# Memory keys split into stages, a new order of feed-forward tiles, and memory heads one chunk earlier in the second mixer

## What was changed

The work on memory keys, until now a projection and then everything else in one call, is called in pieces: projection, scales (ScalarE's part of the norm), cast, and transposes. The keys of memory half 0 are transposed behind the second projection and the pooled-state transposes, those of half 1 behind the sampled input projection; in layer 1 the pieces lie on chunks 2 to 7 of tile 0. In each chunk the memory values go ahead of the head norm. The first feed-forward takes tiles 4 and 2, then 0, 1 and 3; tile 2's norm comes between the two halves of tile 3's output projection and tile 4's; the shared-key norm of tile 0 moves from unit 31 to unit 50 of the second pass. In the second mixer the memory scores and values come one chunk earlier, other banks serve chunks, scores and memory values, and VectorE's mask and forget sums leave the narrow slot for places of their own among the blocks.

```diff
-PASSES = ((0, (4, 0)), (0, (1, 2, 3)), (1, (0, 1, 2)), (1, (3, 4)))
+PASSES = ((0, (4, 2)), (0, (0, 1, 3)), (1, (0, 1, 2)), (1, (3, 4)))
...
-SCORE = ((1, 3), (2, 0))
+SCORE = ((0, 3), (1, 2))
 CHUNKS = (4, 5, 6, 7, 0, 1, 2, 3)
-IPB = {4: 0, 5: 1, 6: 2, 7: 3, 0: 0, 1: 1, 2: 0, 3: 1}
+IPB = {4: 0, 5: 3, 6: 1, 7: 2, 0: 5, 1: 1, 2: 2, 3: 5}
...
-    wS = [sb("wS0", [128, 8, 512], BF16, [place["xn0"]]), sb("wS1", [128, 8, 512], BF16, [place["Vr1"]]),
+    wS = [sb("wS0", [128, 8, 512], BF16, [place["xn2"]]), sb("wS1", [128, 8, 512], BF16, [place["Vr1"]]),
...
-    MEM1 = {4: ("project", 2), 5: ("keys", 2), 6: ("project", 3), 7: ("keys", 3)}
+    MEM1 = {2: (("project", 2),), 3: (("scales", 2),), 4: (("cast", 2), ("project", 3)), 5: (("keys", 2), ("scales", 3)),
+            6: (("cast", 3),), 7: (("keys", 3),)}
+    NEXT0 = (0, 1, 3)
...
-                bn, bd = B.take((2,) if l else (6,), kn), B.take(SIDE if l else (7,), kd)
+                bn, bd = B.take((0,) if l else (6,), kn), B.take(SIDE if l else (7,), kd)
...
         def sample_memory_values(n):
             if 0 <= n < STEPS0:
                 kn = ("mns", n)
-                bk = B.take(SHORT, kn)
+                bk = B.take(MOVED, kn)
...
         memory_project(0, 0)
         norm(("mix", 0, 4))
-        memory_keys(0, 0)
         memory_project(0, 1)
-        memory_keys(0, 1)
-
-        w.wait_ge(T.sem("w0in"), 32)
         for hb in range(2):
...
             tr.then_inc(*B.full(key))
+        memory_keys(0, 0)
+
+        w.wait_ge(T.sem("w0in"), 32)
...
         in_proj(0, 4, w0in)
+        memory_keys(0, 1)
         norm(("mix", 0, 0))
...
-        out_proj(0, 3)
+        out_proj(0, 3, range(4))
         out_proj(0, 4)
+        norm(("ffn", 0, 2))
         norm(("ffn", 0, 4))
-        norm(("ffn", 0, 0))
+        out_proj(0, 3, range(4, 8))
...
-            elif u == 31:
+            elif u == 50:
                 column_sums(0, ALL)
...
-                if g >= 4:
-                    mem_values(1, J, g - 4)
                 if 3 <= g < 7:
-                    mem_scores(1, J, g - 3)
+                    mem_values(1, J, g - 3)
+                if 2 <= g < 6:
+                    mem_scores(1, J, g - 2)
...
-        def memory_keys(k):
+        def memory_scales(k):
             l, mc = UNITS[k]
-            kt = ("mkt", l, mc)
             u = ("m", l, mc)
             w.wait_ge(*T.at("kss", u))
             e.activation(out=small[:, 4:8], in_=small[:, 0:4], func=AF.Ln, scale=1.0 / 128, bias=EPS).then_inc(*T.inc("kln", u))
             w.wait_ge(*T.at("kln", u))
             e.activation(out=small[:, 8:12], in_=small[:, 4:8], func=AF.Exp, scale=-0.5).then_inc(*T.inc("krs", u))
+
+        def memory_cast(k):
+            u = ("m",) + UNITS[k]
             w.wait_ge(*T.at("kn", u))
             if k:
                 w.wait_ge(*B.filled(("mkt",) + UNITS[k - 1]))
-            e.copy(out=kb16[:, :], in_=mout[("k", l, mc)][:, :]).then_inc(*T.inc("kb16", u))
+            e.copy(out=kb16[:, :], in_=mout[("k",) + UNITS[k]][:, :]).then_inc(*T.inc("kb16", u))
+
+        def memory_keys(k):
+            l, mc = UNITS[k]
+            kt = ("mkt", l, mc)
             w.wait_ge(*B.filled(kt))
             e.copy(out=mkT[l][:, :, mc * 128:(mc + 1) * 128], in_=B.tb(kt)[:, 0:512].rearrange("p (h m) -> p h m", h=4)).then_inc(*B.drain(kt))
...
-            elif u == 30:
-                squares(("kv", 0), B.filled(("ip", 1, 4, 3)))
-            elif u == 31:
+            elif u == 49:
+                squares(("kv", 0), B.filled(("gu", 0, 21, 0, 1)))
+            elif u == 50:
                 column_rstd(0)
...
-            step_mask(s - 2)
             step_scores(s - 1)
             step_output(s - 2)
-            step_forgets(s)
...
-        for g in range(4):
-            pool_mean(4, g)
-        for g in range(4):
-            e.tensor_copy(out=zst[:, g, :].rearrange("p (b j) -> p b j", b=BPC), in_=zes[:, g, :, 9:24]).then_inc(*T.inc("zst", g))
...
+                if i == 0 and g < 2:
+                    pool_mean(4, 2 * g)
+                    pool_mean(4, 2 * g + 1)
+                if i == 0 and g == 1:
+                    for g4 in range(4):
+                        e.tensor_copy(out=zst[:, g4, :].rearrange("p (b j) -> p b j", b=BPC), in_=zes[:, g4, :, 9:24]).then_inc(*T.inc("zst", g4))
...
-            elif u == 31:
+            elif u == 50:
                 scaled_rows(0)
...
                 if k % 4 == 1:
+                    step_mask(count["slot"] - 2)
                     step_bias(count["slot"])
+                if k % 4 == 2 and (J or k > 2):
+                    step_forgets(count["slot"] - 1)
```

More of the change, by code:

```diff
@@ L134 @@
 GROUPS = [(0, 4), (4, 4), (8, 4), (12, 4), (16, 4), (20, 2)]
-PASSES = ((0, (4, 0)), (0, (1, 2, 3)), (1, (0, 1, 2)), (1, (3, 4)))
-AT = ({4: 0, 0: 1}, {1: 1, 2: 2, 3: 3}, {0: 1, 1: 2, 2: 3}, {3: 1, 4: 0})
+PASSES = ((0, (4, 2)), (0, (0, 1, 3)), (1, (0, 1, 2)), (1, (3, 4)))
+AT = ({4: 0, 2: 1}, {0: 1, 1: 2, 3: 3}, {0: 1, 1: 2, 2: 3}, {3: 1, 4: 0})
 NBLK = 11
@@ L871, in pe @@
                 chunk0(i, c)
+                if 3 <= g < 7:
+                    mem_values(0, i, g - 3)
                 if 1 <= g <= 4:
@@ L875, in pe @@
                     sample_memory_values(s0 - 2)
+                if i < 3 and g < 2:
+                    load(LOADS[7 + 4 * i + 2 * g:9 + 4 * i + 2 * g], EXTRA)
                 if i and g < 2:
@@ L878, in pe @@
                     pooled(i - 1, 2 * g + 1, EXTRA)
-                if i < 3 and g < 2:
-                    load(LOADS[7 + 4 * i + 2 * g:9 + 4 * i + 2 * g], EXTRA)
-                if g == 2 and i == 0:
+                if g == 3 and i == 0:
                     for g4 in range(4):
                         pooled(4, g4, EXTRA)
-                if 3 <= g < 7:
-                    mem_values(0, i, g - 3)
                 if i and g in OUT0:
@@ L889, in pe @@
                     norm(("mix", 0, i + 1))
-                if i == 0 and g in MEM1:
-                    (memory_project if MEM1[g][0] == "project" else memory_keys)(*UNITS[MEM1[g][1]])
+                for what, k in MEM1.get(g, ()) if i == 0 else ():
+                    if what in ("project", "keys"):
+                        (memory_project if what == "project" else memory_keys)(*UNITS[k])
                 if 2 <= g < 6:
@@ L973, in next_norms @@
             if u in (2, 4, 6):
-                norm(("ffn", 0, u // 2))
+                norm(("ffn", 0, NEXT0[u // 2 - 1]))
         def sample_chain(u):
@@ L1290, in xn_free @@
             if l == 0:
-                return B.filled(("ip", 0, 3, CHUNKS[7])) if i in (2, 3) else B.filled(("op", 0, 4, 7))
+                return B.filled(("ip", 0, 3, CHUNKS[7])) if i in (2, 3) else B.filled(("op", 0, 4 if i == 4 else 3, 7))
             if i == 3:
@@ L1355, in act @@
         norm(("mix", 0, 4))
+        memory_scales(0)
+        memory_cast(0)
+        memory_project(1)
+        memory_scales(1)
         memory_keys(0)
-        memory_project(1)
-        memory_keys(1)
+        memory_cast(1)
         def pool_input(i, c):
@@ L1381, in act @@
             head_norm(0, 4, c)
+        memory_keys(1)
         norm(("mix", 0, 0))
@@ L1390, in act @@
                     pool_input(i, c)
+                if 3 <= g < 7:
+                    den(0, i, g - 3)
                 if 1 <= g <= 4:
                     head_rstd(0, i, CHUNKS[g - 1])
+                if i < 3 and g < 2:
+                    load(LOADS[7 + 4 * i + 2 * g:9 + 4 * i + 2 * g])
                 if i and g < 2:
@@ L1395, in act @@
                     pooled(i - 1, 2 * g + 1)
-                if i < 3 and g < 2:
-                    load(LOADS[7 + 4 * i + 2 * g:9 + 4 * i + 2 * g])
-                if g == 2 and i == 0:
+                if g == 3 and i == 0:
                     for g4 in range(4):
                         pooled(4, g4)
-                if 3 <= g < 7:
-                    den(0, i, g - 3)
                 if 2 <= g <= 4 and i < 3:
@@ L1406, in act @@
                     norm_rstd(("mix", 0, i + 1))
-                if i == 0 and g in MEM1:
-                    (memory_project if MEM1[g][0] == "project" else memory_keys)(MEM1[g][1])
+                for what, k in MEM1.get(g, ()) if i == 0 else ():
+                    {"project": memory_project, "scales": memory_scales, "cast": memory_cast, "keys": memory_keys}[what](k)
                 if g % 2:
@@ L1420, in act @@
         e.copy(out=stg_t(("psp",))[0:15, 0:512], in_=B.t(("zs", 2))[0:15, :]).then_inc(*B.drain(("zs", 2)))
+        norm(("ffn", 0, 2), xn_free(0, 2))
         norm(("ffn", 0, 4), xn_free(0, 4))
-        norm(("ffn", 0, 0), xn_free(0, 0))
         def copies(q):
@@ L1484, in next_norms @@
             if u in (1, 3, 5):
-                squares(("ffn", 0, u // 2 + 1), xn_free(0, u // 2 + 1))
+                squares(("ffn", 0, NEXT0[u // 2]), xn_free(0, NEXT0[u // 2]))
             elif u in (2, 4, 6):
-                norm_rstd(("ffn", 0, u // 2))
```

(29 more changed lines are left out.)

## What the kernel has to compute

```python
def memory_kv(mem, g_mem, w_mem_kv, g_mem_k):
    k, v = jnp.split(rmsnorm(mem, g_mem) @ w_mem_kv, 2, axis=-1)
    k = rmsnorm(k.reshape(B, M, MEM_HEADS, MEM_HEAD_DIM), g_mem_k)
    return k, v.reshape(B, M, MEM_HEADS, MEM_HEAD_DIM)

for l in range(2):
    z = rmsnorm(h, g_mix[l]) @ w_in[l]            # 1024 -> 512 token | 512 memory queries
    z_tok, z_mem = z[..., :512], z[..., 512:]
    if l == 0:
        tok, st = pool_mix(pool_prev[l], z_tok, w_pool[l], pool_scale[l])
    else:
        q = rmsnorm(z_tok.reshape(B, S, 8, 64), g_fox_q[0])
        tok = fox_attention(q, k_all, v_all, f_q, f_all, q_pos, k_pos)
    qm = rmsnorm(z_mem.reshape(B, S, 4, 128), g_mem_q[l])
    mo = mem_attention(qm, mem_k[l], mem_v[l])    # 256 memory rows
    h = h + jnp.concatenate([tok, mo], axis=-1) @ w_out[l]
    h = h + swiglu(rmsnorm(h, g_ffn[l]), w_gu[l], w_down[l])      # width 2816
    if l == 0:
        k_new, v_new, logf_new = shared_kv(h, g_kv, w_kv, g_fox_k, w_fg, b_fg)
```

## The kernel as it stood

| what | before |
|---|---|
| median of three runs | 2107.93 us |
| profiled execution | 2111.96 us |
| span of the slowest core in it | 2110.4 us (cores 2084.7 to 2110.4) |
| TensorE matmul busy | 1849.6 us, 88% |
| VectorE busy | 988.5 us, 47% |
| ScalarE busy | 857.9 us, 41% |
| GpSimd busy | 485.5 us, 23% |
| chain that ended last, TensorE's share | 73% |
| chain that ended last, VectorE's and ScalarE's shares | 9% and 7% |
| gate and up matmuls (L779) | 670.6 us |
| down matmuls (L795) | 339.2 us |
| mean granted clock of TensorE, by core | 0.938 to 0.944 |

### Its profile

One profiled execution on the slowest core, in us unless ns is written; L12 is line 12 of the kernel. 1 busy time (PEld: TensorE's weight loads), 2 busy tenths in 40 slices (PEclk: granted clock), 3 DMA queues, 4 the chain that ended last, 5 costly groups with the idle time before them and its releaser, 6 DMA issues.

```text
span 2110.4 us, 43919 instructions; the slowest of 8 cores (2084.7 to 2110.4 us)
## 1 busy us (share of the span) xinstructions
PE 1849.6 (88%) x15368; PEld 992.9 (47%) x15368; DVE 988.5 (47%) x2078; ACT 857.9 (41%) x1601; POOL 485.5 (23%) x532
## 2 busy tenths in 40 slices
PE   4567888899889999998978788888799999998998
PEld 2233434455445455454544445545444454544655
DVE  3444554644344455356644343423444543555544
ACT  2255442411324324423546667677543234222211
POOL 1121123011013223224431112223133232220110
PEclk8698998899989999998988898989999999999999
DMA  9733335897848767659772224465577877665992
GB/s 205 135 62 74 51 41 85 116 120 91 121 61 118 112 105 110 94 81 177 159 132 41 40 43 62 62 92 83 81 106 110 117 104 107 95 84 81 195 148 74
DMA packets 188172, 209.83 MB, mean 99 GB/s; under 512 B 13132, under 2 KB 125900, under 8 KB 187963
## 3 DMA queue, kind: packets, MB, share of 16 engines
q0 software_dynamic: 173152, 175.29, 59.5%
q1 hardware_dynamic: 14811, 31.74, 4.3%
HBM read 360.69 MB, written 20.51 MB: 181 GB/s over the span
## 4 chain that ended last, share of the span: by engine, by line
PE 73%; DVE 9%; ACT 7%; issue 6%; DMA 3%; ACTq 0%; DVEq 0%; POOL 0%; another core or an unknown queue 0%; SPq 0%; POOLq 0%
PE bank L779 30%; PE bank L795 14%; PE bank L694 3%; PE bank L1091 2%; PE bank L535 2%; DVE xn L1611 2%; PE bank L938 2%; PE bank L664 2%; PE bank L1024 2%; PE bank L757 2%; PE bank L1042 2%; DVE hT L1690 2%; ACT rstd L1191 2%; PE bank L1065 2%; PE bank L496 1%
## 5 line engine op out<-in xcount | busy, mean ns | idle before, releaser
L779 PE MATMUL bank<-xn,wgu 128*128 128x512 bf16 (+1 forms) x3520 | 670.6, 350 | 7.4 <-DVE xn L1611 4.1
L779 PEld LDWEIGHTS bank<-xn,wgu 128*128 128x128 bf16 x3520 | 312.6, 98 | 332.5 <-issue 21.4
L1690 DVE TENSOR_TENSOR hT<-bank,hT 128x512 f32<-128x512 f32 (+1 forms) x560 | 322.3, 606 | 131.4 <-PE bank L1091 64.4
L1822 DVE TENSOR_TENSOR aT<-bank,sg 128x512 bf16<-128x512 f32 (+1 forms) x220 | 133.8, 611 | 472.4 <-PE bank L779 261.8
L795 PE MATMUL bank<-aT,wdn 128*128 128x512 bf16 (+1 forms) x1760 | 339.2, 351 | 14.1 <-DVE hT L1690 12.0
L2310 POOL DMA_INDIRECT Vr<-cv,idx x128 | 124.8, 975 | 580.9 <-PE bank L694 281.9
L795 PEld LDWEIGHTS bank<-aT,wdn 128*128 128x128 bf16 x1760 | 156.3, 98 | 178.0 <-issue 25.3
L1311 ACT ACTIVATE sg<-bank 128x512 f32<-128x512 f32 (+1 forms) x220 | 116.3, 533 | 272.1 <-PE bank L779 267.4
L1547 ACT ACTIVATE PT<-bank,biasJ 128x512 bf16<-128x512 f32 (+3 forms) x320 | 179.1, 623 | 83.0 <-PE bank L1042 40.8
L2245 POOL DMA_DIRECT2D wgu<-w_gu x88 | 78.7, 901 | 362.6 <-PE bank L779 339.2
L1284 ACT ACT_TABLE_LOAD x55 | 70.6, 1283 | 172.2 <-DVE tmpS L1765 146.3
(11 more groups left out here) (281 smaller groups left out, 2193.8 us busy)
## 6 DMA issues: line engine op xcount, KB each, us to landing
wgu<-w_gu POOLq DMA_DIRECT2D x88, 512.0 KB, 11.5
wdn<-w_down POOLq DMA_DIRECT2D x20, 1024.0 KB
stg<-xp SPq DMA_DIRECT2D x16, 512.0 KB
y_p<-stg SPq DMA_DIRECT2D x16, 512.0 KB
wmkv<-w_mkv POOLq DMA_DIRECT2D x4, 1024.0 KB, 41.3
mks<-cmk POOLq DMA_DIRECT2D x16, 256.0 KB, 4.9
mvs<-cmv POOLq DMA_DIRECT2D x16, 256.0 KB, 4.4
Kr<-cmk POOLq DMA_DIRECT2D x16, 256.0 KB
```

The costliest lines, as they stand in the source:

```text
L779: mm = e.matmul(bk[:, 0:n], lhsT=WGU[l][s][:, kk, half, jj * 128:(jj + 1) * 128], rhs=xn[i][:, kk, :], start=kk == 0, stop=kk == 7)
L1690: e.tensor_tensor(out=hT[i][:, c, :], in0=B.t(key)[:, 0:n], in1=hT[i][:, c, :], op=ALU.add).then_inc(*B.drain(key))
L1822: e.tensor_tensor(out=aT[AT[p][i]][:, 2 * jb + jj, :], in0=B.t(key)[:, 0:n], in1=sg[SGS[(l, j, i)]][:, 0:n], op=ALU.mult).then_inc(*B.drai ...
```

## A guess before measuring

The prediction took TensorE, busy 88% of the span, to bound the kernel, so gains come only from closing its gaps. Its terms summed as 16 + 5 + 13 - 5 = 29 us, giving 2079 us, range 2060 to 2100.

## Timing with the edit

Faster: a run takes 2.3% less time than it did.

The changed kernel took 2059.44 us (median of four runs, 2048.82 to 2071.41), beside 2108.89 us for the kernel before (median of four runs, 2104.76 to 2111.39): a ratio of 0.9769, with a 95% interval of 0.9737 to 0.9800. That is some 49 us faster. The prediction was 2079 us with a range of 2060 to 2100: the direction was right, the gain was forecast too small, and the median lies 0.6 us under the range.

The account below looks back on a forecast made before the run.

Parts of the forecast that it names:

- Memory keys: Opening and first mixer: splitting the key work gains 16 of 30.1 us TensorE waits for the cast; the rest comes back.
- The start of the feed-forward: Start of feed-forward: tile 2's norm and half of tile 3's output projection cover a 6.0 us residual-add wait; 5 us gained.
- The late key norm of tile 0: End of second feed-forward pass: the moved norm's squares, sums and scaling stand right ahead of the first key projection; 5 us lost.
- The second mixer: Second mixer: new banks, earlier memory heads and moved forget sums act on 23.9 us of waits; 13 us counted as gained.
- the third piece: Second mixer: moving the forget sums out of narrow slots ends the one long wait for Ps, most of 8.3 us.
- The reason given for the discount: Second mixer: memory scores, asked for one chunk earlier, will wait for their head norm, so 13 of 23.9 us count.
- The strongest case for a slower kernel: VectorE's in-order queue makes removed waits equal ones; late tile-0 norm costs 12 us, not 5; about 2116 us; slower 0.07.

## Review

### Why the prediction was right in direction and too small in size

The main cause of the gain is that waits of TensorE for short chains on other engines were closed in two places. With the memory keys split into stages alone the kernel took 2085.14 us (ratio 0.9864, interval 0.9817 to 0.9910), and the last chunk of the first mixer came 20.9 us earlier. With the second mixer's edits alone it took 2086.92 us (ratio 0.9889, interval 0.9817 to 0.9962), and that mixer fell from 416.7 to 396.1 us. The remaining edits of the first mixer gave 7.8 us more. These three, 20.9 + 20.6 + 7.8 = 49.3 us, are nearly the whole of the 51.8 us between the mean spans of the cores. The second mixer's 20.6 us are 18 to 21 us by which kernel with that mixer unchanged they are measured against (413.8 to 416.7 us).

**Memory keys, forecast 16 us.** The mechanism was right: TensorE waited 30.1 us in four pieces for the cast of the keys, because its transposes stood behind their own projection with little between, and with other matmuls in between these waits are 1.1 us. The size was too small, 20.9 us measured: 10.7 us ahead of the first chunk and 10.2 us behind it. The forecast had 14.1 us come back as other waits. What came back in the trace is 10.2 us: a new wait of 4.5 us for a copy on VectorE in the opening, and 5.7 us more of the sampled scores for the sampled memory output.

**The rest of the first mixer, forecast nothing.** This was left out of the sum. Moving the sampled pool means behind the first loads gave 3 to 4 us, since VectorE had waited 2.00 and 2.81 us for GpSimd ahead of the copy that frees a bank for TensorE. The other bank and the order of memory values, outputs and loads gave about 4 us more, and these were not separated. The bank moved a wait and did not end it: 5.73 us on sampled scores became 5.2 us on sampled transposes.

**The start of the feed-forward, forecast 5 us.** This step was wrong. The wait of 6.0 us for a residual add was taken to lie in the output projection, which the new order could cover. Its row names the down matmul, and the timeline places it between the first down matmuls of the sampled tile and those of the next tile, behind the first group of gate and up matmuls. In the kernel with the new feed-forward order alone it is 6.4 us, in the full change 6.0 us, and from the last chunk to the first gate matmul that kernel needs 43.2 us where the one before needed 43.0, since the split output projection opened a wait of 2.9 us of its own. These two rows, of the kernel before and then the kernel after, core 2, timeline, show it:

```profile
398.94 1.49 PE L795 MATMUL bank<-aT,wdn 128*128 128x512 bf16 x3 [6.41 <-DVE hT L1690]
```

```profile
367.06 5.18 PE L797 MATMUL bank<-aT,wdn 128*128 128x512 bf16 x12 [6.04 <-DVE hT L1704]
```

What stands in the way is seen in VectorE's timeline of the kernel before, core 2, 385 to 402 us:

```profile
392.82 5.39 DVE L1611 SCALAR_TENSOR_TENSOR xn<-hT,vecs,rstd 128x512 bf16<-128x512 f32 x8 [2.74 <-ACT rstd L1193]
398.12 1.67 DVE L1690 TENSOR_TENSOR hT<-bank,hT 128x128 f32<-128x128 f32 x8
```

VectorE scales a norm for a later tile for 5.39 us and takes the residual adds that free the banks only behind it. The kernel after has the same two rows with 5.39 and 1.67 us, so neither the tile order nor the split touches the cause.

**The late key norm of tile 0, forecast as 5 us lost.** Too large as a term, and wrong as a net. The shared-key stage took 125.7 us in the kernel with the new order alone, 3.9 us more than before, but three kernels that leave this norm in place have 123.9 to 125.0 us, so the cost is between 0.7 and 3.9 us. The feed-forward, from which that norm had gone, was 4.9 us shorter (592.7 beside 597.6 us). The forecast had only the cost. The terms of 5 us gained and 5 us lost cancelled in the sum, and the whole feed-forward part measured 1 us gained: that these two came out nearly right together is luck.

**The second mixer, forecast 13 us.** The banks and the earlier heads do what was said, but they are worth more, and the third piece did not come. With the earlier memory heads and the new banks alone the mixer took 399.3 us, 17.4 us less than before (14.5 to 15.5 us less than in three other kernels with this mixer unchanged). With the moved mask and forget sums as well it took 396.1 us. Of these 3.2 us, 2.3 us lie behind the last block, where one wait fell from 2.7 to 0.8 us; the rest is less than executions of one kernel differ by. The moved sums did nothing at the long wait for Ps (the attention weights of the sampled rows): that one is 7.6 us before and 7.6 us after. It lies behind the mixer's last block, as VectorE's timeline with the second mixer's edits alone shows, core 2:

```profile
1464.31 5.38 DVE L1611 SCALAR_TENSOR_TENSOR xn<-hT,vecs,rstd 128x512 bf16<-128x512 f32 x8
1469.61 0.18 DVE L1704 TENSOR_TENSOR Ps<-Ps,masks_b 128x64 bf16<-128x64 bf16 x1
```

The masking of Ps stands behind residual adds and the norms of two tiles, of 5.4 us each, and no edit touches that order. The reason given for the discount failed too: memory scores for their head norm waited 4.7 us in four pieces before and not at all after. What came in their place is a wait of the memory values for the memory output in the same bank, 6.5 us in twelve pieces, and on two cores 4.4 us of block scores for a head norm.

A head stretch is the stretch from a tile's first input projection to its first block scores. How it gained 2.5 us is seen in one tile. TensorE's waits in the third head stretch, core 2, before:

```profile
PE bank L1024 <- DVE QC L1654: 2.5, 2, 1.2
PE bank L577 <- DVE QC L1654: 1.1, 1, 1.1
PE bank L588 <- ACT Pm L1251: 0.6, 1, 0.6
PE bank L526 <- ACT sq L1230: 0.5, 2, 0.4
```

and after:

```profile
PE bank L590 <- DVE QC L1677: 1.6, 3, 0.7
```

The sums are 4.7 and 1.6 us. Chunks 2 and 3 had to wait for the bank of a chunk two places earlier, whose head norm was not through; with bank 5 and three places between, they don't.

**What the sum of waits did not hold.** The four head stretches give 10.4 us of the second mixer's 20.6; the block stretches between them give 8.5 us (5.5 to 6.0 us against other kernels with this mixer unchanged) and the output projection behind them 1.7 us. In the first block stretch the granted clock of TensorE moved. Its windows, core 2, before and then after, and between them core 7 before:

```profile
1107.90:1137.00 29.10, 22.88 (x312) 16.40 (x312) 16.57 (x38) 18.97 (x41) 5.48 (x6) 0.72 0.37 56
```

```profile
1111.50:1139.40 27.90, 20.54 (x314) 14.74 (x314) 16.57 (x38) 18.32 (x41) 5.47 (x6) 0.87 0.38 58
```

```profile
1086.10:1112.80 26.70, 20.17 (x313) 14.50 (x313) 16.52 (x38) 17.99 (x40) 5.47 (x6) 0.87 0.42 61
```

The stretch is 2.4 us shorter while TensorE is busy 2.7 us less for the same work, at a mean granted clock of 0.87 in place of 0.72: more of it ran at 2.4 GHz and less at 1.2 GHz. Over the cores this mean clock was 0.72 to 0.93 before and 0.87 to 1.00 after. Core 7 of the kernel before had 0.87 too and took 27.9 us, so an estimate from these three windows is 1.2 us of the 2.4 us with the clock and 1.2 us at equal clock, where the block scores' wait of 1.7 us for the memory output is gone. No run separates the two. Of the later block stretches on core 2 the second and fourth rose as well, from 0.87 to 0.94 and 0.93; the third fell from 0.92 to 0.87 and took 80.5 and 81.0 us. The prediction priced waits alone, and had no term for the clock. The Trainium skill, in "TensorE: Matmul & The Clock Gate", section "What's actually happening", says that the default state is throttled and activity releases the throttle. No run here shows which activity raised the clock in this stretch: the head stretch just ahead of it had 0.93 before and 0.90 after, with TensorE busy 23.3 of 28.3 us and 24.4 of 26.5 us.

The strongest case for a slower kernel, that VectorE's order would turn the removed waits into equal ones, happened only in part: 5.2 us and 4.5 us in the first mixer with its opening, and 6.5 us in the second. Its price does not add up either: with nothing gained and 12 us for the late norm the sum is 2120 us, and not the 2116 us given. The Trainium skill, in "PSUM — Partial Sum Buffer", section "Engine vs sequencer instructions", says that the queues of ScalarE, VectorE and GpSimd are strictly first in, first out. The pool means show it here, with a copy for another engine's bank standing 4.8 us behind waits that have nothing to do with it.

### What to carry to other kernels

When TensorE's transposes depend on a short chain through VectorE and ScalarE that starts at TensorE's own projection, put other matmuls between them: here that returned 20.9 of 30.1 us of waits. Look at how many fills lie between two uses of a bank that a norm drains: here a refill two chunks later waited 1.2 us each time, and one three chunks later did not. Look then which instruction a new order of fills lets wait in its place. The two long waits that this change left, 6.0 us at the down matmul and 7.6 us for Ps, both stand behind norms of 5.4 us each in VectorE's order, so a next change would start there. Before a wait is priced, find its position in the timeline and not only its row in a list of totals: two of the terms forecast here belonged to waits that stood elsewhere than the change. And before a stage's difference of 2 to 4 us is put down to an edit, compare it with executions whose stage is unchanged: here those differ by 2.9 us in the second mixer and 3.2 us in the shared keys.

### What the runs showed of the hardware that was not expected

The same work ran at a different mean granted clock from core to core of one execution: in the first block stretch of the second mixer, with the kernel before, 0.72 on core 2 (29.1 us) and 0.87 on core 7 (27.9 us). With the change the cores had 0.87 to 1.00 in it, and core 2 took 26.7 us. From 50 to 100 us the mean granted clock went from 0.65 to 0.76 and TensorE's busy time from 24.6 to 36.5 us in 50, with somewhat more work in that window. Whether a stage's clock rises by its own shorter waits or by those of the stage ahead no run here shows.
